# First prompt scores, their maximum and the first key turn moved ahead of the last request's products; sampled turns split in two steps

## The diff under test

The scores of the first prompt unit are made between the key product and the value product of the last request. Their maximum and the first turn of sampled window keys stand on VectorE ahead of the combining of that value product; their exponentials stand on ScalarE right behind the last request's hidden layer, ahead of the second group's sampled exponential. For this the mask row moves out of the compression weights' memory into weight slot 4, it is written earlier, and the load of an output weight into slot 4 waits for the last maximum of the prompt. The sampled compressed probabilities are turned in one step and multiplied with the values in the next, for both groups; the second group's use banks 4, 5 and 7 in place of 0 to 3. The turn of a paired sampled unit is split: its first eight blocks as before, its other eight and the new keys' block behind the values of a prompt unit.

```diff
-        mask_row = lambda i: free1[:, 3104 + 384 - i * P:3104 + 512]
+        mask_row = lambda i: wr_flat[:, 4096 + 384 - i * P:4096 + 512]
...
-        CMP_PARTS = {4: ("scores", 0), 5: ("group", 0), 6: ("values", 0), 8: ("scores", 1)}
+        CMP_PARTS = {4: ("scores", 0), 5: ("group", 0), 6: ("turn", 0), 7: ("values", 0), 8: ("scores", 1)}
         plan = []
         for n in range(-1, NU + 3):
-            if 0 <= n < NU:
+            if 0 < n < NU:
                 plan.append(("prompt", "scores", n))
...
+            if n == 1:
+                plan.append(("sample_cmp", "turn", 1))
...
-            if n == 1:
+            if n == 2:
                 plan.append(("sample_cmp", "values", 1))
             for k, (G, e) in enumerate(sample_units):
                 for part, at in SAMPLE_PARTS.items():
-                    if n == BASE[k] + at and (part != "output" or e == 2):
+                    if n == BASE[k] + at and n >= 0 and (part != "output" or e == 2):
                         plan.append(("sample", part, (k, G, e)))
...
                 plan.append(("prompt", "values", n - 3))
+            for k, (G, e) in enumerate(sample_units):
+                if n == BASE[k] + SAMPLE_PARTS["turn"] and e is not None:
+                    plan.append(("sample", "turn1", (k, G, e)))
...
                     if x:
                         compress2(us[x - 1])
+                    if u == us[-1]:
+                        pe.wait_ge(sem("kT_copied"), after("kT_copied", (l, "w")))
+                        pe.wait_ge(sem("q_roped"), after("q_roped", (l, 3)))
+                        prompt_scores(l, 0)
                     product(u, 1)
...
-                    b = take((l, G, "Scs"), "quad")
+                    b = take((l, G, "Scs"), "three" if G else "quad")
...
+            def turn_pair(u, r, x):
+                b = take((u, "pt", x), "three")
+                for s in range(8):
+                    c = (8 * x + s) * P
+                    i = nc.tensor.transpose(pst[:, b, 64 * s:64 * s + 64], sQ[r, c:c + P], ident[r, r])
+                i.then_inc(sem("turned"), up("turned", (u, "pt", x)))
...
                     r = slice(32 * e, 32 * e + 64)
-                    for x in range(2):
-                        b = take((u, "pt", x), "three")
-                        for s in range(8):
-                            c = (8 * x + s) * P
-                            i = nc.tensor.transpose(pst[:, b, 64 * s:64 * s + 64], sQ[r, c:c + P], ident[r, r])
-                        i.then_inc(sem("turned"), up("turned", (u, "pt", x)))
+                    turn_pair(u, r, 0)
+                elif part == "turn1":
+                    r = slice(32 * e, 32 * e + 64)
+                    turn_pair(u, r, 1)
                     b = take((u, "ptn"), "three")
...
-                if 0 <= n - unit_no[l, "out", 0] < NW and n % NW != 4:
+                if 0 <= n - unit_no[l, "out", 0] < NW and n % NW == 4:
+                    sp.wait_ge(sem("neg_max"), after("neg_max", (l, NU - 1)))
+                elif 0 <= n - unit_no[l, "out", 0] < NW:
                     for s, n_ in freed(("a", load_no[l, "slc", 5 if n % NW < 4 else 4])):
...
-                cache(l * A0 + NCMP + NA)
-                po.wait_ge(sem("compressed"), after("compressed", (compressed_units(l)[-1], 1)))
                 nc.gpsimd.memset(mask_row(3)[:, 0:384], 0.0).then_inc(sem("mask_ready"), up("mask_ready"))
                 nc.gpsimd.tensor_copy(mask_row(0), cst[:, K_CAUS:K_CAUS + P]).then_inc(sem("mask_ready"), up("mask_ready", l))
+                cache(l * A0 + NCMP + NA)
...
+                us = compressed_units(l)
+                for i, u in enumerate(us):
+                    compress(u, us[i - 1] if i else (l - 1, "cmp", DB - 1) if l else None)
+                    if u == us[-1]:
+                        ac.wait_ge(sem("kv_stored_c"), after("kv_stored_c", l))
+                        p_exp(0)
...
-                    if part == "turn" and e is not None:
+                    if part == "turn1":
...
-                    else:
+                    elif part == "turn":
                         copy_ts((l, G, "cs"), P, 127)
+                    else:
                         ve.wait_ge(sem("summed_values"), after("summed_values", (l, G, "cs")))
...
+                    if x == len(us) - 1:
+                        ve.wait_ge(sem("mask_ready"), after("mask_ready", l))
+                        p_max(0)
+                        sample_part("keys", 0, *sample_units[0])
+                        combine(u, 1, before(x))
+                        second_layer(u)
```

More of the change, by code:

```diff
@@ L562, in compress2, with prompt_scores @@
                     i.then_inc(sem("compressed2"), up("compressed2", (u, v)))
+            def prompt_scores(l, n):
+                i, br, gs = prompt_units[n]
+                L = (i + 1) * P
+                b = take((l, n, "S"), "two")
+                for x, g in enumerate(gs):
+                    for h in range(2):
+                        j = mm(pst[:, b + h, x * L:(x + 1) * L], qrT[h * HD:(h + 1) * HD, g, i * P:(i + 1) * P],
+                               kT[br][h * HD:(h + 1) * HD, 0:L], True, True)
+                j.then_inc(sem("scored"), up("scored", (l, n)))
             def prompt_attention(l):
                 st = {}
[L567 to L575, removed]
                 def turn(n):
@@ L648, in prompt_attention @@
                     elif what == "scores":
-                        scores(n)
+                        prompt_scores(l, n)
                     elif what == "turn":
@@ L663, in sample_cmp @@
                 elif part == "group":
-                    b = take((l, G, "gsum"), "quad")
+                    b = take((l, G, "gsum"), "three" if G else "quad")
                     pe.wait_ge(sem("pn_ready"), after("pn_ready", (l, G)))
@@ L667, in sample_cmp @@
                     i.then_inc(sem("group_summed"), up("group_summed", (l, G)))
-                else:
-                    b = take((l, G, "Tcs"), "quad")
-                    n = slot((l, G, "cs"), (l, G, "Tcs"))
+                elif part == "turn":
+                    b = take((l, G, "Tcs"), "three" if G else "quad")
+                    slot((l, G, "cs"), (l, G, "Tcs"))
                     i = nc.tensor.transpose(pst[0:127, b, 0:P], cmp_p, ident)
                     i.then_inc(sem("turned"), up("turned", (l, G, "cs")))
-                    b = take((l, G, "Ocs"), "quad")
+                else:
+                    n = S.slot_of[l, G, "cs"]
+                    b = take((l, G, "Ocs"), "three" if G else "quad")
                     pe.wait_ge(sem("copied_v"), after("copied_v", (l, G, "cs")))
@@ L871, in _ @@
                 compress(l, compressed_units(l))
-                pe.wait_ge(sem("kT_copied"), after("kT_copied", (l, "w")))
-                pe.wait_ge(sem("q_roped"), after("q_roped", (l, 3)))
                 pe.wait_ge(sem("vbd_built"), after("vbd_built", l))
@@ L1565, in _ @@
                         ac.wait_ge(sem("kT_copied"), now("kT_copied"))
[L1566 to L1577, removed]
                 def p_exp(n):
@@ L1594, in p_exp @@
                     ac.wait_ge(sem("p_exp"), now("p_exp"))
+                us = compressed_units(l)
[4 more added lines that the diff above has]
+                        p_exp(0)
+                    if CMP_PARTS.get(i, ("", 0))[0] != "scores":
+                        continue
+                    G = CMP_PARTS[i][1]
+                    ac.wait_ge(sem("neg_max"), after("neg_max", (l, G, "cs")))
+                    if G:
+                        ac.wait_ge(sem("turned"), after("turned", (l, 0, "cs")))
+                    b = psk((l, G, "Scs"))
+                    act(cmp_p, pst[:, b, 0:127], ACT.Exp, bias=sm[:, 40 + G:41 + G], accum_out=sm[:, 42 + G:43 + G]).then_inc(sem("p_exp"), up("p_exp", (l, G, "cs"), frees=[("psum", (l, G, "Scs"))]))
+                    ac.wait_ge(sem("p_exp"), now("p_exp"))
                 def p_copy(n):
@@ L1629, in _ @@
                 ac.wait_ge(sem("qrep_copied_a"), now("qrep_copied_a"))
-                ac.wait_ge(sem("kv_stored_c"), after("kv_stored_c", l))
                 for who_, what, n in plan:
@@ L2080, in sample_cmp @@
                         ve.wait_ge(sem("selected"), now("selected"))
+                    elif part == "turn":
+                        copy_ts((l, G, "cs"), P, 127)
                     else:
-                        copy_ts((l, G, "cs"), P, 127)
                         ve.wait_ge(sem("summed_values"), after("summed_values", (l, G, "cs")))
@@ L2112, in second_layer @@
                                 ve.wait_ge(sem("vbd_built" if g == 3 else "vector_step"), now("vbd_built" if g == 3 else "vector_step"))
[L2115 to L2134, removed]
                 def p_max(n):
@@ L2189, in copy_o, with copy_first @@
                     ve.wait_ge(sem("oT_copied"), now("oT_copied"))
+                def copy_first(k, u):
+                    if k:
```

(30 more changed lines are left out.)

## The program it belongs to

```python
def _compress(rows, pe, w1, b1, w2):        # per request: keys and values of 32 rows -> one
    ...
    ua = jnp.einsum('bnshd,sdf->bnhf', ch + pe[:CMP_STRIDE, None, :], w1[:CMP_STRIDE])
    ub = jnp.einsum('bnshd,sdf->bnhf', ch + pe[CMP_STRIDE:, None, :], w1[CMP_STRIDE:])
    hid = jax.nn.gelu(ua[:, :-1] + ub[:, 1:] + b1)
    return jnp.einsum('bnhf,fd->bnhd', hid, w2)

def _nsa_core(q_c, q_r, q_pos, kc, vc, c_end, ks_blk, vs_blk, kw, vw, w_pos, gates):
    ...
    s = jnp.einsum('bthgd,bchd->bthgc', q_c, kc) * scale            # compressed keys
    p_cmp = _masked_softmax(s, mc)
    o_cmp = jnp.einsum('bthgc,bchd->bthgd', p_cmp.astype(vc.dtype), vc)
    score = _cmp_to_slc(p_cmp.sum(axis=3), n_slc)                   # group sum, then block choice
    ...
    _, idx = lax.top_k(score, k_sel)
    ...                                                             # chosen blocks
    s = jnp.einsum('bthgd,bhtkld->bthgkl', q_r, gk) * scale
    p = _masked_softmax(...)
    o_slc = jnp.einsum('bthgkl,bhtkld->bthgd', p.astype(gv.dtype), gv)
    s = jnp.einsum('bthgd,bshd->bthgs', q_r, kw) * scale            # window
    p = _masked_softmax(s, mw)
    o_win = jnp.einsum('bthgs,bshd->bthgd', p.astype(vw.dtype), vw)
    return gates[..., 0:1] * o_cmp + gates[..., 1:2] * o_slc + gates[..., 2:3] * o_win
```

## The kernel as it stood

| | before |
|---|---|
| Time, median of 3 | 2097.13 us (2094.71 to 2097.45) |
| Time of the profiled execution | 2097.34 us |
| Its span | 2095.3 us |
| Mean granted clock of TensorE | 0.96 |
| TensorE matmul (PE) busy | 1988.0 us, 95% |
| TensorE weight load (PEld) busy | 1635.1 us, 78% |
| VectorE (DVE) busy | 1116.4 us, 53% |
| GpSimd (POOL) busy | 581.3 us, 28% |
| ScalarE (ACT) busy | 484.3 us, 23% |
| DMA | 205.33 MB, mean 98 GB/s |

### Profiler output for the unedited kernel

One profiled execution on the slowest core, in us unless ns is written; L12 is line 12 of the kernel. 1 busy time (PEld: TensorE's weight loads), 2 busy tenths in 40 slices (PEclk: granted clock), 3 DMA queues, 4 the chain that ended last, 5 costly groups with the idle time before them and its releaser, 6 DMA issues. The chain is left out here.

```text
span 2095.3 us, 32226 instructions
## 1 busy us (share of the span) xinstructions
PE 1988.0 (95%) x12314; PEld 1635.1 (78%) x12314; DVE 1116.4 (53%) x2225; ACT 484.3 (23%) x1106; POOL 581.3 (28%) x722
## 2 busy tenths in 40 slices
PE   7999997888999999999999999788899999999997
PEld 6789985556888888888887899755578888888885
DVE  4466846772355455454446767377615454554524
ACT  3341113332221111012224211133332211111121
POOL 2001313433223233333300123054421323333322
PEclk8999977989999999999999999679999999999998
DMA  9404532440223222224521064314312323223211
GB/s 282 105 1 153 172 121 86 167 152 11 82 81 91 78 83 81 81 81 113 164 72 34 12 222 137 156 52 192 91 31 61 96 75 95 86 75 88 81 31 49
DMA packets 246647, 205.33 MB, mean 98 GB/s; under 512 B 26808, under 2 KB 232352, under 8 KB 244064
## 3 DMA queue, kind: packets, MB, share of 16 engines
q1 hardware_dynamic: 231680, 126.13, 21.0%
q0 software_dynamic: 14816, 77.15, 10.0%
HBM read 197.09 MB, written 14.48 MB: 101 GB/s over the span
## 5 line engine op out<-in xcount | busy, mean ns | idle before, releaser
L907 PE MATMUL ps<-ar,w 128*128 128x272 f32 x960 | 226.5, 392 | 0.0
L405 PE MATMUL ps<-hT,wr 128*128 128x272 f32 x896 | 212.7, 395 | 0.7 <-ACT ov L1524 0.6
L907 PEld LDWEIGHTS ps<-ar,w 128*128 128x128 f32 x960 | 182.4, 190 | 37.6
L405 PEld LDWEIGHTS ps<-hT,wr 128*128 128x128 f32 x896 | 171.0, 191 | 36.9 <-issue 1.5
L1692 ACT ACTIVATE ar<-ps 128x272 f32<-128x272 f32 x168 | 66.8, 398 | 541.1 <-PE ps L907 365.6
L405 PE MATMUL ps<-hT,ar 128*128 128x272 f32 x640 | 151.5, 393 | 0.8 <-ACT ov L1524 0.6
L405 PEld LDWEIGHTS ps<-hT,ar 128*128 128x128 f32 x640 | 121.3, 190 | 27.1 <-issue 2.4
L1309 POOL TENSOR_TENSOR ar<-ar 128x272 f32<-128x272 f32 x56 | 48.9, 874 | 308.0 <-ACT ar L1692 308.0
L1249 POOL TENSOR_SCALAR ov<-ov,sm 128x128 f32<-128x128 f32 (+3 forms) x92 | 95.0, 1045 | 124.0 <-DVE sm L2157 124.0
L405 PE MATMUL ps<-ov,wr 128*128 128x272 f32 x480 | 115.1, 392 | 0.0
L1208 POOL DMA_INDIRECT ar<-in_cache_cmp_kv,idi x64 | 64.6, 1010 | 181.2 <-PE ps L527 76.0
(11 more groups left out here) (396 smaller groups left out, 3886.8 us busy)
## 6 DMA issues: line engine op xcount, KB each, us to landing
wr<-in_ffn_w_in SPq DMA_DIRECT2D x53, 512.0 KB, 3.8
ar<-in_ffn_w_in SPq DMA_DIRECT2D x43, 512.0 KB, 4.1
wr<-in_ffn_w_down SPq DMA_DIRECT2D x27, 512.0 KB, 3.8
ar<-in_ffn_w_down SPq DMA_DIRECT2D x21, 512.0 KB, 3.8
ar<-in_cache_win_kv POOLq DMA_DIRECT2D x4, 2048.0 KB, 8.3
out_s_win<-in_cache_win_kv SPq DMA_DIRECT2D x16, 508.0 KB, 7.8
wr<-in_w_in SPq DMA_DIRECT2D x14, 512.0 KB, 3.5
ar<-in_w_in SPq DMA_DIRECT2D x12, 512.0 KB, 3.6
```

The source lines that it names most:

```text
L405: mm = lambda o, a, b, st, sp: nc.tensor.matmul(o, a, b, start=st, stop=sp)
L907: j = nc.tensor.matmul(pst[:, b + i, 0:TH], w[:, k, :], rhs(k), start=first and k == 0, stop=k == 3, skip_group_check=True)
```

## Timing with the edit

Change in run time: -1.5%.

The changed kernel takes 2064.77 us (median of 4, 2063.81 to 2069.55) against 2097.29 us before (median of 4, 2094.71 to 2099.18). The ratio is 0.9854 with a 95% interval of 0.9839 to 0.9869, 32.5 us less. Measured once more, later, beside one of the experiments, it took 2068.2 us against 2098.08 us, a ratio of 0.9856 (0.9835 to 0.9876).

What follows compares the result with a forecast made beforehand. TensorE was taken to set the kernel's end. Savings of 2 x 3.5 + 4.4 = 11.4 us, plus some 2 us from the clock, made about 13.5 us: 2083.5 us predicted, range 2070 to 2095 us.

Steps and rivals of the forecast that it cites:

- The sum: Whole kernel: 2 x 3.5 us at the prompt attention step plus 4.4 us paired turns, 11.4; with clock about 13.5 us.
- the largest item of the sum: Step from compression to prompt attention: 3.5 us saved per layer, twice, out of 10.6 us of waits per layer.
- the ones that I listed: TensorE waits: 12.7 us behind exponentials, 8.5 us behind L2181, and 8.8 us for L1786 in paired turns.
- The clock term: Around the waits, granted clock 0.66: less standing should return some 2 us more.
- The moved scores, maximum and exponentials: Step to prompt attention: group sum only about 0.5 us earlier, third unit's scores 3 to 4 us earlier.
- The mechanism that I named against them: First unit's scores hold two PSUM banks next given to the sampled queries' spread, which waits for 2.8 us of exponentials.
- the wait that I named: Paired sampled turns: TensorE waits 8.8 us for L1786; splitting should hide about half, 4.4 us.
- The danger that I named: Spread's wait breaks up TensorE's work, low clock starts there and lasts, late output weight holds back loads: about 2104 us.
- The output weight that waits for the last maximum: Out-projection weights: their new wait on the last maximum should stay hidden under the last units' work.

## Review

### Why the prediction was right in its direction and wrong in its size

The forecast was 2083.5 us with a range of 2070 to 2095 us; the time is 2064.77 us. Faster was right. The sum held 13.5 us and the kernel gained 32.5 us (29.9 us when both were measured once more). The direction was right in good part by luck: most of the gain comes from a place that the sum left out, and the largest item of the sum, 7 us for the work moved ahead, brought nothing that the runs could tell from zero.

**The main cause was left out of the sum.** I took the change to act at the step from compression to attention and in the paired sampled turns, whose waits are the ones that I listed. The largest part lies earlier: the first group's compressed probabilities, turned and multiplied in one step after the seventh request. TensorE stood there for 2.32 us in layer 0 and 2.74 us in layer 1 while VectorE turned other rows, and the granted clock went from 1.00 to 0.50 for the 16 us behind it; the same work took 8.1 us at a clock of 1.00 in the changed kernel. Splitting that one step, with nothing else changed, took the kernel from 2096.58 to 2077.13 us, 19.5 us; joining it again in the changed kernel gave 2086.2 us, against 2064.77 and 2068.2 us of the changed kernel in two other measurements. Some 5 us of the 19.5 are the two stands; the other 14 to 15 us are mostly work at half clock that now runs at full clock. Filling the stand with 20 useless transposes, with the order unchanged, kept the clock at 1.00 and made the kernel 9.5 us faster, so what costs the clock is the standing still and not the place of the values.

The profile of before has the lines for it. These are waits of TensorE in the kernel before, whole execution and then the window of the earlier stretch:

```profile
PE ps L405 <- issue: 5.1, 2, 2.7
```

```profile
280.00:310.00 30.00, 26.70 (x159) 25.48 (x157) 10.23 (x16) 1.83 (x6) 1.81 (x2) 0.66 0.37 141
```

A wait of 5.1 us in two pieces, one per layer, has "issue" for a releaser and names no engine; VectorE's copy ended at 285.13 us, 0.1 us before TensorE went on at 285.23 us. The sum passed over it. The window, 280 to 310 us of layer 0, has a mean clock of 0.66 though this stand is the only wait of note in it, which asks what the stand did to the work behind it.

**The clock term was mis-sized.** I gave 2 us for the clock in all. TensorE was busy for 1988.0 us before and for 1957.1 us after with the same matmuls: 31 us of matmul time went, nearly the whole gain, and the mean granted clock rose from 0.96 to 0.978. The time in which it was not busy fell by only 2 us, from 107.3 to 105.2 us. The sum priced the waits by their own length and left the work behind them nearly free; up to the last request's key product, the stand of 2.32 us cost 10 us, itself included.

**The moved scores, maximum and exponentials brought next to nothing.** I gave 3.5 us per layer to them together with the second group's turn, set one step ahead of its values. The mechanism that I named against them was right: the spread of the sampled queries waits for the banks of the first unit's scores. In the changed kernel's timeline of TensorE:

```profile
307.88 0.42 PE L410 MATMUL ps<-turned,ov 128*32 128x127 f32 x8
311.64 3.35 PE L410 MATMUL ps<-ov,cst 128*32 128x256 f32 x32 [3.34 <-ACT ov L1594]
314.92 1.08 PE L410 MATMUL ps<-hT,ov 64*128 64x32 f32 x16
318.52 0.77 PE L410 MATMUL ps<-hT,cst 128*128 128x127 f32 x2 [2.52 <-DVE hT L2082]
...
328.57 2.08 PE L410 MATMUL ps<-ov 64*128 64x256 f32 x8 [2.73 <-ACT ov L1594]
...
342.88 4.73 PE L410 MATMUL ps<-ar,w 32*32 32x512 f32 x32 [1.62 <-DVE ar L2205]
```

The stand of 6.33 us before the second group's sum became 3.34 us before the spread (the 32 products at 311.64 us) and 2.52 us before the sum. The spread, which took 1.93 us, takes 3.35 us, since the clock falls at the first of its products instead of later. The 4.25 us before the second group's values are gone, as I had said, but 2.73 us stand before the third unit's scores instead, and 1.62 us before the products with the next window keys (342.88 us).

To leave out what the first group's split brings, I count from the last request's key product in layer 0 and compare with the kernel that has this split alone. The second group's sum comes after 27.8 us in the changed kernel and after 27.0 us there: 0.7 us later, where I had 0.5 us earlier. The third unit's scores come after 37.8 us and after 39.2 us: 1.4 us earlier, where I had 3 to 4 us. Up to the output projection nothing of that is left: 196.1 us in the changed kernel without the paired split, 196.2 us with the first group's split alone. In whole times, the changed kernel without the paired split took 0.9887 and 0.9912 of the time before, the kernel with the first group's split alone 0.9895: no difference that was measured. The moved work and the second group's split were not run apart, so that they bring nothing is shown of the two together.

**The paired turns were worth more than I gave, and not by the wait that I named.** I gave 4.4 us, half of the 8.8 us of waiting, as hidden by the split. Putting the halves together again cost 9.3 us (2077.47 against 2068.2 us). The wait was not hidden: it moved to the values behind the turn (7.3 us against 6.3 us in layer 0). The mean granted clock was higher with the split, 0.975 against 0.969 at the median. Of the 6.5 us between two profiled executions, 2.3 us lie in the two attention stages; the other 4.2 us lie nearly all in places that the split does not touch, and no run shows why they go with it.

**The danger that I named came only in part.** The spread's wait did break up TensorE's work earlier, and the clock fell at the spread's first products. But it was back at 1.00 from 315 to 317 us of layer 0 before it fell again, and the whole stays clear of the 2104 us. The output weight that waits for the last maximum delayed nothing: ahead of the output projection TensorE stands for 1.01 us behind a step of VectorE, in both kernels and both layers, and for no weight.

Still open: why the split of the paired turns goes with a higher clock outside the attention as well, why the clock falls behind some short stands and not behind others, and whether the moved scores would gain if the spread had other banks; none of this was tried.

### What to carry to other kernels

On a kernel whose TensorE is busy for 95% of the time, look at the granted clock by stretch before you price the waits. Here a stretch at 0.50 with no idle time in it had a stand just ahead, and that stand cost itself and the half-speed work behind it. Put a copy that TensorE waits for and the product that needs it one unit of work apart, and where that can't be done, try useless matmuls in the gap (here they paid 9.5 us). Read a wait with no named releaser as a wait all the same: find what the other engines ended just then.

### What the runs showed of the hardware

- TensorE had been busy for 80.75 of 82.6 us when it stood for 2.32 us. The granted clock, 1.00 until then, was 0.50 when it went on, and stayed there for 16 us of unbroken work up to the last request's key product. It rose within that product: its first 16 matmuls took 3.73 us, the next 16 2.28 us, and the 16 behind them 1.95 us.
- Standing is not charged the same each time. In one execution of one kernel the clock stayed at 1.00 behind 1.76 us in layer 0 and fell behind 2.87 us in layer 1. In the changed kernel's first profile the clock fell in layer 1 within the products behind a stand of 1.63 us (16 of them took 3.65 us), and in layer 0 the same stand left it at 1.00 (2.06 us).
- A much shorter stand can be followed by a fall too. In three of the profiled executions (one of the kernel with the first group's split alone, one of the changed kernel, one of the changed kernel without the paired split) TensorE waited 0.59, 0.79 and 0.90 us for ScalarE amid the 62-column products of layer 1, and 1.4 to 2.5 us after that the clock went to 0.50 and stayed there into the last request's key product. Up to that product this made 2.3 to 3.4 us, the stands included. No run shows that these stands are the cause.
- So one program has many times: the kernel before took from 2089.22 to 2106.16 us in 16 executions, with mean granted clocks from 0.959 to 0.966, and the faster ones mostly have the higher clocks. The Trainium skill, "TensorE: Matmul & The Clock Gate", section "What's actually happening", says that the count of slow matmuls of one kernel at its start varies from run to run. The runs here counted no slow matmuls, but their mean clocks vary in the same way.
